# Eleven modulation chunks moved to GpSimd in a one-core transformer stack

### What does this kernel compute?

```python
c_act = jax.nn.silu(c)                        # 1 x 1024
for l in range(2):
    mod = c_act @ ada_w[l] + ada_b[l]         # ada_w[l]: 1024 x 6144
    sh1, sc1, g1, sh2, sc2, g2 = jnp.split(mod, 6, axis=-1)
    hn = modulate(rms_norm(h, norm_mix_g[l]), sh1, sc1)
    mix = hgrn2_mixer(hn, ...) if l < 1 else stick_breaking_mixer(hn, ...)
    h = h + g1[:, None, :] * mix
    hn = modulate(rms_norm(h, norm_ffn_g[l]), sh2, sc2)
    h = h + g2[:, None, :] * peer_ffn(hn, ...)
    if l == 0:                                # kv_ada_w: 1024 x 2048
        shift, scale = jnp.split(c_act @ kv_ada_w + kv_ada_b, 2, axis=-1)
        k_sh, v_sh = shared_kv(h, shift, scale, ...)
```

### Which lines change?

GpSimd folds the eleven odd chunks from 5 to 25. It multiplies the whole 128 x 8 x 512 tile in place by the activated condition, spread along the columns, and then adds halves: 4 slices onto 4, 2 onto 2, and the last 1 onto 1 into the accumulator row. Its instructions wait for one another. Eight of these chunks were VectorE's and three (17, 19, 21) were PE's; chunk 22 and 24 and the even chunks from 4 to 16 stay with VectorE. GpSimd issues the load of the next chunk before it folds its own. The waits on a folded chunk now go to one of two counters.

```diff
-        BY_PE = [j < 4 or 17 <= j < 22 or j >= 26 for j in range(NCHUNK)]
+        BY_PE = [j < 4 or j in (18, 20) or j >= 26 for j in range(NCHUNK)]
+        BY_POOL = [5 <= j <= 25 and j % 2 == 1 for j in range(NCHUNK)]
...
         def mods_pool(pool):
+            link = linker(pool, "pool")
+            pool.wait_ge(sem("c_silu"), 2)
             for j in range(FIRST_CHUNKS, NCHUNK + 6):
...
                 if j < NCHUNK:
-                    pool.wait_ge(sem("mod_acc"), j - 1 if j >= FIRST_CHUNKS + 2 else j - FIRST_CHUNKS + 1)
+                    mod_accumulated(pool, j - 2 if j >= FIRST_CHUNKS + 2 else j - FIRST_CHUNKS)
                     mod_load(pool, j)
...
+                if j - 1 < NCHUNK and BY_POOL[j - 1]:
+                    mod_acc_pool(pool, j - 1, link)
+
+        def mod_acc_pool(pool, j, link):
+
+            pool.wait_ge(sem("mod_mm"), j - 1)
+            mod_arrived(pool, j)
+            w = lambda k, n: MOD_W(j)[:, k:k + n, :]
+            link(pool.tensor_tensor(w(0, KD), w(0, KD), mem("tiny", 104, (1, KD), (0, 512)), ALU.mult))
+            link(pool.tensor_tensor(w(0, 4), w(0, 4), w(4, 4), ALU.add))
+            link(pool.tensor_tensor(w(0, 2), w(0, 2), w(2, 2), ALU.add))
+            ins = pool.tensor_tensor(MOD_ACC(j), w(0, 1), w(1, 1), ALU.add)
+            ins.then_inc(sem("mod_acc_pool"), 1)
+
+        def mod_accumulated(eng, j):
+
+            if BY_POOL[j]:
+                eng.wait_ge(sem("mod_acc_pool"), sum(BY_POOL[:j + 1]))
+            else:
+                eng.wait_ge(sem("mod_acc"), j + 1 - sum(BY_POOL[:j + 1]))
...
         def mod_acc_dve(dve, j, link):
 
+            if BY_POOL[j]:
+                return
             if j >= 2:
                 dve.wait_ge(sem("mod_mm"), j - 1)
...
         def mod_parts_pe(pe, j):
...
-                pe.wait_ge(sem("mod_acc"), j - 1)
+                mod_accumulated(pe, max(i for i in range(j) if BY_PE[i] and i % 2 == j % 2))
...
         def mod_sum_pe(pe, j):
 
-            pe.wait_ge(sem("mod_acc"), j + 1)
+            mod_accumulated(pe, j)
```

More of the change, by code:

```diff
@@ L480, in x_copy_dve @@
             else:
-                dve.wait_ge(sem("mod_acc"), NCHUNK)
+                mod_accumulated(dve, NCHUNK - 1)
             if t and t % 2 == 0:
```

### What does the profiler show before the change?

How to read it: one execution, slowest core, us unless ns; L and a number is a source line. 1 busy time by engine, 2 the same in 40 slices (tenths; PEclk the granted TensorE clock), 3 DMA queues, 4 the chain that set the end, 5 groups by cost and what they waited for, 6 DMA issues and landing times.

```text
span 2754.8 us, 37025 instructions
## 1 busy us (share of the span) xinstructions
PE 2011.2 (73%) x14537; PEld 1257.1 (46%) x14537; DVE 1475.9 (54%) x3358; ACT 488.4 (18%) x820; POOL 1195.9 (43%) x1389
## 2 busy tenths in 40 slices
PE   5999686688486865688946388748598978777753
PEld 3666473435054441356523166333287654444431
DVE  2777899742885286763562686792136232212213
ACT  2203212021112410104310101210113111111101
POOL 1111346665665766765765655675500012212211
PEclk9999798899797987899978689879699989989976
DMA  8996689999999999999999989999854558999996
GB/s 315 340 363 231 248 318 403 406 403 358 407 397 403 406 401 400 391 402 391 389 393 350 357 306 359 367 398 388 318 186 150 229 207 355 400 427 415 413 428 278
DMA packets 244823, 970.70 MB, mean 352 GB/s; under 512 B 28029, under 2 KB 30181, under 8 KB 232391
## 3 DMA queue, kind: packets, MB, share of 16 engines
q0 software_dynamic: 193696, 696.80, 66.0%
q1 hardware_dynamic: 44688, 265.32, 24.1%
q10 hardware_dynamic: 6296, 6.57, 0.7%
HBM read 951.92 MB, written 16.68 MB: 352 GB/s over the span
## 4 chain that ended last, share of the span: by engine, by line
PE 30%; DMA 30%; DVE 15%; POOL 13%; issue 8%; ACT 3%; SPq 1%; POOLq 0%; DVEq 0%; ACTq 0%
PE psum L203 18%; POOL arena L456 12%; DMA arena<-in_peer_v_dram,arena 10%; DMA y_slots<-arena 7%; DVE arena L468 6%; DMA arena<-in_w_up_dram 5%; PE psum L563 4%; DMA arena<-in_peer_u_dram,arena 4%; PE psum L2426 1%; DMA arena<-in_hgrn_w_in_dram 1%; DVE arena L668 1%; DMA arena<-in_w_in_dram 1%; DMA arena<-in_ada_w_dram 1%; PE psum L1456 1%; SPq L612 1%
## 5 line engine op out<-in xcount | busy, mean ns | idle before, releaser
L203 PE MATMUL psum<-arena 128*128 128x256 f32 (+3 forms) x3784 | 973.1, 419 | 119.7 <-DMA arena<-in_hgrn_w_in_dram 33.4
L203 PEld LDWEIGHTS psum<-arena 128*128 128x128 f32 x3784 | 710.9, 198 | 386.5 <-issue 223.4
L468 DVE CUSTOM_DVE_ANT_0 arena<-arena,psum 128x1024 f32<-128x1024 f32 x512 | 596.3, 1217 | 115.8 <-DMA arena<-in_peer_u_dram,arena 114.6
L456 POOL DMA_INDIRECT arena<-in_peer_v_dram,arena x512 | 497.7, 972 | 314.4 <-PE psum L563 154.7
L456 POOL DMA_INDIRECT arena<-in_peer_u_dram,arena x512 | 492.8, 962 | 284.1 <-issue 141.1
L563 PE MATMUL psum<-arena 128*32 128x512 f32 x2048 | 317.7, 752 | 239.1 <-DMA arena<-in_peer_v_dram,arena 235.8
L2501 POOL DMA_DIRECT2D y_slots<-arena x188 | 93.4, 497 | 400.4 <-DVE arena L2487 376.0
L563 PEld LDWEIGHTS psum<-arena 128*32 128x32 f32 x2048 | 69.7, 126 | 431.3 <-issue 415.1
L2426 PE MATMUL psum<-arena 128*32 128x256 f32 x3008 | 197.6, 421 | 67.7 <-DMA arena<-in_w_up_dram 57.5
L2426 PEld LDWEIGHTS psum<-arena 128*32 128x32 f32 x3008 | 104.4, 121 | 147.0 <-issue 97.6
L2487 DVE COPY arena<-psum 128x256 f32<-128x256 f32 x47 | 20.0, 425 | 255.7 <-DMA y_slots<-arena 249.7
(11 more groups left out here) (378 smaller groups left out, 2027.4 us busy)
## 6 DMA issues: line engine op xcount, KB each, us to landing
arena<-in_w_gate_dram SPq DMA_DIRECT2D x32, 2048.0 KB, 19.1
arena<-in_w_up_dram SPq DMA_DIRECT2D x32, 2048.0 KB, 23.2
arena<-in_w_down_dram SPq DMA_DIRECT2D x32, 2048.0 KB, 16.1
arena<-in_ada_w_dram POOLq DMA_DIRECT2D x20, 2048.0 KB, 10.9
arena<-in_hgrn_w_in_dram SPq DMA_DIRECT2D x10, 2048.0 KB, 14.0
arena<-in_kv_w_dram POOLq DMA_DIRECT2D x8, 2048.0 KB, 14.9
arena<-in_w_in_dram POOLq DMA_DIRECT2D x7, 2048.0 KB, 11.9
arena<-in_w_in_dram SPq DMA_DIRECT2D x7, 2048.0 KB, 7.9
```

Source lines behind the costliest of these rows:

```text
L203: last = pe.matmul(o, lhsT=lhs(k), rhs=rhs(k), start=start and k == 0, stop=stop and k == n - 1)
L456: pool.indirect_dma_start(RING(n, k), None, (U_TAB, V_TAB)[v], bass.IndirectOffsetOnAxis(ap=at, axis=0))\
L468: last = dve.tensor_tensor_reduce(out=row, in0=row, in1=bank(XB0, 0, D), scale=1.0, scalar=0.0, op0=ALU.mult, op1=ALU.add, accum_out=par_s ...
```

### How long did it take before?

| | |
|---|---|
| time, median of 3 | 2760.54 us |
| the profiled execution: its time, its span | 2756.79 us, 2754.8 us |
| busy over the span: PE, VectorE (DVE), ScalarE (ACT), GpSimd (POOL) | 73%, 54%, 18%, 43% |
| VectorE folding chunks (L668), busy | 89.5 us in 119 instructions, 43.6 to 281.2 us |
| chunk loads by GpSimd (L612) | 24, issued from 27.5 to 282.2 us |
| first gather of the PEER experts (L456) | 316.39 us |
| mean GB/s of DMA over the span | 352 |

### Faster or slower?

Run time went up by 2.8%.

The changed kernel took 2834.85 us, the median of 4 runs (2831.4 to 2835.54), against 2758.64 us for the kernel before in its 4 runs: a ratio of 1.0284, 95% interval 1.0262 to 1.0307. It is 76 us slower. The profiled execution has a span of 2833.9 us.

What follows compares the result with a forecast made beforehand. The prediction took the odd chunks' single buffer (fold, issue, landing) to set the HGRN2 stage's pace. Ten cycles add about 35 to 70 us, 55 taken, nothing later giving it back: 2815 us, range 2770 to 2860.

Steps and rivals of the forecast that it cites:

- the one buffer of the odd chunks turns more slowly: HGRN2, first half of tokens: next odd chunk loads only after the fold; 16 + 0.9 + 12.0, 29 us a pair against 22.
- The length of the fold: GpSimd's fold of one odd chunk, 7680 elements: 12.6 us at least, about 18 us by estimate, 16 us taken.
- The sum over the stage: Ten cycles, chunk 5 to 25: about 70 us added, about 35 with landings nearer 8.4 us; 55 us taken.
- the even 22 us a pair: Chunk loads 4 to 27 in the kernel before: issued at 11.1 us a chunk, or 22 us a pair.
- what VectorE is spared: HGRN2 stage: eight chunks, 50 us of work, leave VectorE; at most 30 us of its folding is on the chain.
- The strongest way to the other side: GpSimd folds in about 12 us, loads land in 8.4, 25 us come off the chain: 2735 us; faster by over 0.5%: 0.13.

### Why the forecast of "slower" came true, and which terms were off

The forecast was 2815 us, 2770 to 2860, slower with a chance of 0.77. Measured were 2834.85 us against 2758.64.

**The main cause, foreseen: the one buffer of the odd chunks turns more slowly.** The forecast took 16 us for GpSimd's fold of a chunk, 0.9 us to issue the next odd load and 12.0 us for it to land, 29 us a pair of chunks against 22 us before. Measured are 15.8 us of work (16.1 from the first start to the last end), some 1 us of other issues, and 8.4 to 13.2 us to land, 9.6 in the mean of chunks 7 to 25. The landing is counted from the start of the issue, so the forecast had the 0.9 us twice. Where the fold waits for nothing but its load, a turn is 25 to 30 us, in the middle of the chain of waits 27.1 and 27.2 us.

That this is what costs the time is shown by taking GpSimd's arithmetic away and keeping the hold: with tiny memsets that hold the buffer for 16 us (the product and three quarters of the sum left out), the first gather of experts starts at 385.3 us, against 316.4 before the change and 398.5 after it, 69 of 82 us, and the kernel takes 2817.48 us, a ratio of 1.0213 where the change has 1.0284. The kernel before with nothing changed but 10 us of such memsets ahead of each odd load from chunk 7 on has its first gather at 390.2 us and takes 2826.29 us (ratio 1.0244); there the even loads, behind in GpSimd's list, come late too. With a hold of 11 us instead of 16 the gather starts at 336.7 us. And with the three chunks given back that PE had folded, it comes 31 us earlier, at 367.5 us, and the kernel takes 2808.07 us. No run gave the odd chunks a second buffer, so that the loss goes away with one is not shown.

**The length of the fold: right, from thin rows.** The forecast built it from a memset (0.93 ns an element) and a one-input select (1.64 ns), adding as much again for a second input: 18 us at most likely, 16 taken. The adds took 4.51 us for 2048 elements where nothing disturbed them, 2.2 ns an element. The multiplication took 7.02 us for 4096, 1.7 ns an element: its second operand is one value repeated 512 times. That this makes it cheaper is shown in the kernel before with added GpSimd arithmetic, where a multiplication of 128x2048 took 3.60 us with such an operand and 4.52 us with one read in full. Undisturbed a fold takes 7.0 + 4.5 + 2.3 + 1.3 = 15.1 us; the rest of the 15.8 us is what VectorE costs it. The Trainium skill, GPSIMD Engine Reference, section "3.1 Elementwise — side-by-side cycle accounting", gives 4497 ns for an add of 2048 float32 elements; this trace agrees, 4.5 us.

**The sum over the stage: too small.** The forecast made 35 us of ten turns with quick landings, 70 us with slow ones, and took 55. The stage grew by 82 us, above both, of which 77 us are still there when GpSimd turns to the experts of the third layer, at 2302.87 us against 2225.83. The step that was off is the even 22 us a pair of the kernel before. The odd loads go out at these times (us):

| load of chunk | before | changed | later by |
|---|---|---|---|
| 7 | 67.93 | 66.93 | -1.0 |
| 15 | 154.09 | 183.60 | 29.5 |
| 23 | 217.33 | 286.90 | 69.6 |
| 25 | 261.30 | 321.31 | 60.0 |
| 27 | 282.21 | 367.04 | 84.8 |

From chunk 15 to 23, where PE had folded chunks 17 to 21, a pair took only 13 to 18 us before and takes 25 to 27 now: half of the loss arises there, and giving three of these chunks back to PE wins 31 us. Ahead of chunk 25 the kernel before itself spends 44 us, because VectorE folds chunk 22 and 23 late in its fixed list, and 10 us of the delay are absorbed. The last turns, 34.6 and 43.6 us from fold to fold, are long because GpSimd, before it folds its own chunk, waits 15.2 and 23.0 us for VectorE to fold the even one. The kernel before has waits of 15.2 and 21.0 us in this stretch too, but no fold of 16 us behind them on GpSimd: the last step alone adds 25 us. The forecast had no term for that. So it is partly luck that 55 us came near the 76 that were measured: with the turns of 27 us that the trace shows its own sum gives 50 us, and what it lacked was left to the width of its range.

**Missing altogether: VectorE stalls beside GpSimd's arithmetic.** The forecast counted what VectorE is spared and took its other instructions as unchanged. They gained 100 us: 1531.0 us busy in the changed kernel, 1430.5 with the same list and memsets in place of GpSimd's products and adds. On the path this is 13 us (398.5 against 385.3 us). VectorE is busy for 86 of the 90 us from 120 to 210, yet the stalls cost nothing there: the first ten of the eleven folds start within 2.5 us of the memsets that stand in their place. Nearly all of the 13 us arises in the last turn, where the fold starts at 349.08 us against 337.92. What the stalls add to GpSimd's own fold, 15.8 against 15.1 us, is not in the 13 us, since the memsets held the buffer for the longer time. The changed kernel's timeline of VectorE ahead of that last fold:

```profile
304.97 17.05 DVE L1292 SCALAR_TENSOR_TENSOR arena<-arena 128x128 f32<-128x128 f32 x8
...
341.58 5.48 DVE L693 SCALAR_TENSOR_TENSOR arena<-arena 128x512 f32<-128x512 f32 x7
```

and that of the kernel with 16 us of memsets in place of GpSimd's products and adds:

```profile
304.74 2.18 DVE L1291 SCALAR_TENSOR_TENSOR arena<-arena 128x128 f32<-128x128 f32 x8
...
330.44 5.48 DVE L692 SCALAR_TENSOR_TENSOR arena<-arena 128x512 f32<-128x512 f32 x7
```

The same eight instructions take 17.05 us beside a fold and 2.18 beside the memsets, and the fold of chunk 24 behind them, which GpSimd's next load waits for, starts 11 us later; the last turn is 43.6 us against 32.7.

**The strongest way to the other side** needed a fold of 12 us, landings of 8.4 us and 25 us won by VectorE. The fold was not 12 us. Even with only 11 us of hold and hardly any stalls the gather started 20 us later than before the change, so the 25 us of VectorE's folding on the chain did not come off either.

**The rival theory, that the stalls set the loss, falls.** With the fold cut into 15 short instructions VectorE's busy time fell by 38 us, the fold grew from 15.8 to 18.9 us, and the kernel became slower still: 2855.01 us, first gather at 419.0 us. It is not a harmless effect for all that: the kernel before, with GpSimd arithmetic beside it that holds no buffer, took 2856.56 us. There VectorE folds 17 chunks and its busy time rose by 118 us; that it therefore sets the pace is argued from this, not shown by a run.

### What carries over to other kernels?

Before work is moved to a slower engine, ask which buffer it holds while it works: the new turn (hold, then issue to landing) less the old one, summed over the turns, is the price, however idle the engine that takes the work was. Take the old turn place by place, not as a mean: here it was 13 us in one stretch and 44 us in another. Where a chunk stream has two buffers and loads of 9 to 13 us, a fold of 16 us can't keep a pace of 22 us a pair. And count VectorE's instructions with two operands in SBUF as longer beside GpSimd arithmetic.

### What did the runs show of the hardware?

- VectorE instructions that read two operands from SBUF are held up while GpSimd runs an elementwise product or sum: 128x128 ones went from 347 to 2033 ns in the mean, 128x512 products from 684 to 4120 ns. A one-operand TENSOR_SCALAR within SBUF (128x256) went from 450 to 1832 ns. A copy from PSUM beside the same GpSimd instruction kept its 0.68 us. The Trainium skill, GPSIMD Engine Reference, section "1. Specifications", says that SBUF interfaces are shared and that contention arises with VectorE instructions with two SBUF inputs or in a mode that uses two ports; these rows agree for the instructions with two SBUF inputs.
- The second kind is named in the Trainium skill, VectorE: DVE Perf Modes, section "Mode 2×_2P — use both read ports for one tensor": an instruction with one tensor within SBUF may read it through both ports. The slowed TENSOR_SCALAR fits that; no run here isolates it.
- It is waiting in turn, not half speed. Four VectorE products of 128x512 took 6.91, 5.00, 2.83 and 1.74 us, and each ended 0.55 us after the end of the GpSimd instruction that it had met. In the changed kernel's trace up to 420 us this holds for all 37 VectorE instructions that were held up (over 1.3 times the shortest of their kind): each ends a short time after a GpSimd product or sum, the same for the same shape (0.55 us for 128x512 with two operands in SBUF, 0.15 us for 128x128). With GpSimd's work in 128x512 pieces the same four took 1512 ns each.
- The instruction that is already running goes first. At 165.26 us GpSimd's multiplication started beside VectorE products at work until 166.34 us; they kept their 0.68 us, and it took 7.96 us instead of 7.02.
- GpSimd suffers less in this kernel: its multiplication took 7.02 us undisturbed and 7.96 at most, its adds of 2048 elements 4.5 and up to 5.4 us.
- A chain of 93 memsets of 128x1 on GpSimd takes 14.5 to 15.1 us, and the long stalls of VectorE are gone beside it (its 128x512 folding steps are back at 752 ns): a way to hold a buffer for a chosen time.
